# A gate tile's matmuls cut 13 to 3 instead of 11 to 5 around the second score pair, and a second buffer for its tanh

## Chip, cores and metric

The kernel runs on all 8 cores of one Trainium2 chip, one copy of the program on each, with no exchange between them. The metric is the device time of the slowest core in microseconds (us).

## What is computed

One layer of a decoder. Ten projections of a normed input come from one matrix. Branch A is grouped-query attention over a window of 128 earlier positions. Branch B is a short gated convolution. Each is multiplied by its SiLU gate and projected, and both are merged by sigmoid gates:

```python
xn = _rms_norm(h, norm_w)
p = jnp.einsum('ntd,de->nte', xn, w_in)
q, k, v, z_a, b, c, hc, z_b, g_a, g_b = jnp.split(p, _split_points(), axis=-1)
q = _rope(_rms_norm(q.reshape(n, t, N_HEADS, HEAD_DIM), q_norm_w), pos)
k = _rope(_rms_norm(k.reshape(n, t, N_KV_HEADS, HEAD_DIM), k_norm_w), pos)
o_a = attend(q, k, v, sinks)
u = jnp.where(valid[None, :, None], c * hc, 0)
u_ext = jnp.concatenate([conv_prefix.astype(u.dtype), u], axis=1)
o_b = b * _causal_conv(u_ext, conv_w)
br_a = jnp.einsum('nte,ed->ntd', o_a * jax.nn.silu(z_a), w_proj_a)
br_b = jnp.einsum('nte,ed->ntd', o_b * jax.nn.silu(z_b), w_proj_b)
mixed = jax.nn.sigmoid(g_a) * br_a + jax.nn.sigmoid(g_b) * br_b
return h + jnp.einsum('ntd,de->nte', mixed, w_out), k, v, u_ext
```

The prompt has 16384 positions, the samples 128 sequences of 8 new positions with a cache of 128 keys each. The width is 1024, with 16 heads of 64 and 4 heads for keys and values. Weights are float32 in memory and bfloat16 in the matmuls.

## The kernel before

**Tiles.** Each core has 2048 prompt positions (16 blocks of 128), 16 sample sequences (one block, SAMPLE) and a halo block with the 128 positions ahead of its own. The normed input stands transposed in xnT, [128, 8, 2304] in bfloat16: partitions hold 128 of the 1024 channels, the second index the eight groups of channels, the columns the positions. Columns 2048 to 2175 are the samples, 2176 to 2303 the halo.

**Stages.** First x is normed and transposed while the first convolution tiles run. Then the projections of q, k and v run among more convolution tiles, then attention among the last convolution tiles and the first merge tiles, then merge tiles alone, and last the output projection.

**Order of the work.** make_plan writes one list of events, and each engine's program walks through it and issues its part of each event. So each engine's order is fixed when the program is built, and engines meet by semaphores alone. Attention is a sequence of 34 steps i (a block u and one of two groups of heads, gp). A step has the events S0, FA, S1, FB and then one to three convolution or merge events (B, M, M4), with PV of step i-1 among them:

- S0 and S1: two matmuls each, 64 rows against 512 query columns, into the two banks of SC (L577; the samples' cached keys in L570). S1 writes the banks that S0 wrote, so it waits for s_exp, the exponential of S0.
- FA and FB: one gate tile f = i + 3, that is 256 channels of z_a for 256 positions, 16 matmuls of 256 columns into bank 4 or 7 (L596). FA waits for s_zg, the gating of tile f - 2, which used the same bank. FA_SHARE = 11 of the 16 stand in FA, the other 5 in FB. Tiles 0 and 1 are the samples' and have 32 matmuls of 128 columns. They are issued ahead of step 0, where there are no score pairs.
- B: eight matmuls of 512 columns for one of the four parts c, h, z_b and b of a convolution tile (L536). M: eight for one of the four parts of a merge tile (L676). M4: a merge tile of the samples (L637).
- PV: 16 matmuls of 65 columns, probabilities against values (L626). They wait for the mask.

**ScalarE** in a step: the exponential of S0 into PT (L832), the exponential of S1, the tanh of the gate tile from its bank into th (L839), and then what the step's B or M events want: an eviction into cbuf (L733), the convolution's last tap into ybuf (L755), tanh for the merge (L855, L858). The tanh waits for s_za (the 16 matmuls are done) and for s_zg of tile f - 1, since th is one buffer.

**VectorE** in a step: the mask of step i-1 (L888), gating of a tile, za = (th + 1) x bank (L994), the product of attention's output with its gate into qT (L978), which waits for the transposing DMA on SP's queue (s_onb to s_oT), then the taps and products of the convolution (L902 to L961) or of the merge (L1001 to L1017), and the row sums, their reciprocal and the normalisation of PV (L1150 to L1157). For the first tile of each half (every fourth) the gating stands behind the product into qT.

Of the kernel before, what the change touches and what calls it, by code (L numbers as in the profile page):

```python
# [53 lines left out]
NF = 2 + 32  # L54
LEAD = 3
RING = 8
FA_SHARE = 11
Q_SMALL = 0.6
Q_FULL_TILES = (4 + Q_SMALL) * (Q_J - PRE_J) - 2.2

# [140 lines left out]
def build_program():  # L201
# [42 lines left out]
    def sb(name, off, shape, dt=F32):  # L244
        return nc.alloc_sbuf_tensor_at("s_" + name, shape, dt, offset=BASE + off)
# [5 lines left out]
    with contextlib.ExitStack() as st:  # L251
# [75 lines left out]
        za = [sb("za%d" % i, R2 + (32896, 16384)[i], [128, 8, 256]) for i in range(2)]  # L327
        za_s = sb("za_s", 129216 + 2 * 2048, [128, 8, 128])
        PT = [sb("PT%d" % i, R2 + 41088 + 4096 * i, [128, 2, 2, 512], BF16) for i in range(2)]
        th = sb("th", R2 + 49280, [128, 512])  # L330

        oT = [sb("oT%d" % i, R2 + (16384, 24576)[i // 2] + 1024 * (i % 2), [128, 4, 128], BF16) for i in range(4)]
        onb = [sb("onb%d" % i, R2 + 51328 + 1024 * i, [128, 4, 128], BF16) for i in range(2)]
# [364 lines left out]
        def scalar_program(e):  # L698
# [12 lines left out]
            for ev in plan:  # L711
# [60 lines left out]
                elif ev[0] == "Q":  # L772
                    t = ev[1]
                    if t == 0:
                        e.preload_act_table_set("natural_log_exp_and_others")
                    if t < NQ:
                        n = t
                        kind, u = QITEMS[n]
                        w = n_heads(n) * 64
                        acc = bank(Q_BANK[n % 4])  # L780
                        e.wait_ge(s_qmm, n + 1)
                        if n >= 2:
                            e.wait_ge(s_ssum, n - 1)
                        e.activation(out=sq[n % 2][:, 0:w], in_=acc[:, 0:w], func=AF.Square).then_inc(s_sq, 1)  # L784
                        if kind == "kv":
                            if n == 0:
                                e.wait_ge(s_ones, 1)
                            if u in (15, SAMPLE):
                                if u == 15:
                                    e.wait_ge(d_kv[SAMPLE], 32 * NSEQ)  # L790
                                e.copy(out=vf[:], in_=acc[:, 256:512]).then_inc(s_vf, 1)
                            e.copy(out=V65[:, u, :, 0:64],
                                   in_=acc[:, 256:512].rearrange("p (g d) -> p g d", d=64)).then_inc(s_v, 1)
                    n = t - 2
                    if 0 <= n < NQ:
                        nh = n_heads(n)
                        e.wait_ge(s_ssum, n + 1)
                        if n >= 2:
                            e.wait_ge(s_qn, n - 1)
                        e.activation(out=rq[n % 2][:, 0:nh], in_=ssq[n % 2][:, 0:nh], func=AF.Ln, bias=EPS,  # L800
                                     scale=1.0 / 64).then_inc(s_qln, 1)
                        e.wait_ge(s_qln, n + 1)
                        e.activation(out=rq[n % 2][:, 0:nh], in_=rq[n % 2][:, 0:nh], func=AF.Exp,  # L803
                                     scale=-0.5).then_inc(s_rq, 1)
                    n = t - 3
                    if 0 <= n < NQ and QITEMS[n][0] != "kv":
                        e.wait_ge(s_rs, n + 1)
                        e.wait_ge(s_rq, n + 1)
                        e.wait_ge(d_qT[n % NQB], 16 * (n // NQB))
                        for h in range(8):  # L810
                            ins = e.activation(out=qb[n % NQB][:, h * 64:(h + 1) * 64], in_=qr[n % 3][:, h * 64:(h + 1) * 64],  # L811
                                               func=AF.Copy, scale=rq[n % 2][:, h:h + 1])
                        ins.then_inc(s_qn, 1)
                elif ev == ("S0", -LEAD):
                    e.preload_act_table_set("exp_and_others")
                    e.wait_ge(d_kv[15], 32)
                    e.wait_ge(d_const, 64)
                    e.activation(out=esink[:], in_=esink[:], func=AF.Exp)
                    e.activation(out=esink_s[:], in_=esink_s[:], func=AF.Exp).then_inc(s_es, 1)
                elif ev[0] in ("S0", "S1") and 0 <= ev[1] < NS:  # L820
                    i, kb = ev[1], int(ev[0][1])
                    e.wait_ge(s_sc, 2 * i + kb + 1)
                    if i >= 2:
                        e.wait_ge(s_pv, i - 1)
                    p = PT[i % 2][:, kb, :, :]
                    if STEPS[i][0] == SAMPLE and kb == 1:
                        for g2 in range(2):
                            ins = e.activation(out=p[:, g2, :].rearrange("p (s c t) -> p c s t", c=4, t=8),
                                               in_=SC[:, g2, :].rearrange("p (c s t) -> p c s t", c=4, t=8),
                                               func=AF.Exp, scale=0.125)  # L830
                    else:
                        ins = e.activation(out=p, in_=SC[:], func=AF.Exp, scale=0.125)  # L832
                    ins.then_inc(s_exp, 1)
                elif ev[0] == "FB" and fill_of(ev[1]) is not None:
                    f = fill_of(ev[1])
                    e.wait_ge(s_za, f + 1)
                    if f >= 1:
                        e.wait_ge(s_zg, f)
                    e.activation(out=th[:], in_=bank(ZA_BANK[f % 2]), func=AF.Tanh, scale=0.5).then_inc(s_th, 1)  # L839
                elif ev[0] == "M4":  # L840
                    j = ev[1]
                    e.wait_ge(s_ms, j + 1)
                    if j > 0:
                        e.wait_ge(s_mixs, j)
                    e.activation(out=sgs[:].rearrange("p a b -> p (a b)"), in_=merge_bank(*ev)[:, 0:256],
                                 func=AF.Tanh, scale=0.5).then_inc(s_ss, 1)
                elif ev[0] == "M" and ev[1] < NM and ev[2] in (0, 2):
                    _, m, ty = ev
                    if m == 0:
                        e.wait_ge(s_ob, NB)  # L850
                    if m >= 2:
                        e.wait_ge(s_mix, m - 1)
                    if ty == 0:
                        e.wait_ge(s_ga, m + 1)
                        e.activation(out=sga[m % 2][:], in_=merge_bank(*ev), func=AF.Tanh, scale=0.5).then_inc(s_sa, 1)  # L855
                    else:
                        e.wait_ge(s_gb, m + 1)
                        e.activation(out=sgb[m % 2][:], in_=merge_bank(*ev), func=AF.Tanh, scale=0.5).then_inc(s_sb, 1)  # L858


        def vector_program(e):
# [119 lines left out]
            def gate_tile(f):  # L981
# [5 lines left out]
                else:  # L987
# [3 lines left out]
                    elif half == 1:  # L991
                        e.wait_ge(s_gate, 2)
                    dst = za[half % 2][:, 2 * jp:2 * jp + 2, :].rearrange("p a b -> p (a b)")
                e.scalar_tensor_tensor(out=dst, in0=th[:], scalar=1.0, in1=bank(ZA_BANK[f % 2]), op0=ALU.add,  # L994
                                       op1=ALU.mult).then_inc(s_zg, 1)

            def gate_a(m):
# [411 lines left out]
```

## Time and profile before

| | |
|---|---|
| runs of the kernel, us | 799.63 (median of 3; 795.59 to 886.15) |
| profiled execution, slowest core, span | 796.8 us (the page gives no other time for it) |
| span of the other cores | 788.9 to 796.4 us |
| TensorE busy | 749.3 us, 94% |
| VectorE busy | 478.4 us, 60% |
| ScalarE busy | 377.2 us, 47% |

The span is from the first to the last instruction of one core in one execution. A busy time is a union of an engine's instructions; matmuls overlap, so that eight matmuls of 512 columns are busy for 1.89 us although the last starts 1.51 after the first. Where one core's rows are shown it is core 3, the slowest.

### The profile page before, as it was taken

Reading aid. Unit: us, or ns where it says so; the run is one execution under the profiler, and the core shown is the slowest. Engines: PE = TensorE matmul, PEld = TensorE weight load, DVE = VectorE, ACT = ScalarE, POOL = GpSimd, SP = SyncE. Lnnn points to the kernel's source line nnn. Section 1 sums busy time; section 2 is a strip of 40 time slices with the busy share of each in tenths; the row PEclk is TensorE's granted clock in tenths of the full one; section 3 lists DMA queues with packets and bytes.
Section 4 is the critical chain, followed back from the end, with each engine's and each line's share of the span. In section 5 each row is a group of like instructions: output and inputs, shape, how many; then the busy total and the mean of one; then the engine's idle time right before and its main releaser. Section 6 shows DMA issues by size and latency. Waiting matters only on the chain.

```text
span 796.8 us, 15342 instructions; the slowest of 8 cores (788.9 to 796.8 us)
## 1 busy us (share of the span) xinstructions
PE 749.3 (94%) x4804; PEld 384.1 (48%) x4804; DVE 478.4 (60%) x789; ACT 377.2 (47%) x901; POOL 94.5 (12%) x193
## 2 busy tenths in 40 slices
PE   1689999999999999999999999998999999999998
PEld 1444454454444444356555666664444444444443
DVE  1456576987978878756887676676422333223343
ACT  3566545458988988955655554454111111111000
POOL 2312236010101001100000111112111111100000
PEclk9999999999999999999999999999999999999999
DMA  8846661192627526680233444456633339500973
GB/s 202 202 135 134 134 98 33 21 148 54 105 65 113 96 57 107 109 111 10 53 52 50 74 81 74 74 81 88 113 54 54 53 61 209 94 8 28 331 288 145
DMA packets 72623, 79.66 MB, mean 100 GB/s; under 512 B 47648, under 2 KB 48288, under 8 KB 71904
## 3 DMA queue, kind: packets, MB, share of 16 engines
q0 software_dynamic: 17968, 35.32, 28.9%
q1 hardware_dynamic: 54576, 43.37, 20.9%
q8 instruction: 40, 0.66, 0.3%
q14 instruction: 39, 0.32, 0.1%
HBM read 93.78 MB, written 13.51 MB: 135 GB/s over the span
## 4 chain that ended last, share of the span: by engine, by line
PE 79%; DMA 6%; DVE 5%; ACT 4%; issue 4%; POOL 0%; SPq 0%; DVEq 0%; ACTq 0%; POOLq 0%
PE p_pair L676 26%; PE p_pair L536 24%; PE p_pair L553 10%; PE p_pair L693 7%; PE p_pair L596 6%; DMA s_oT<-s_onb 4%; DMA s_xbuf<-xin 2%; PE p_pair L577 2%; PE p_pair L637 1%; PE p_pair L626 1%; ACT s_qb L811 1%; PE p_pair L513 1%; DVE s_xnb L864 1%; ACT s_PT L832 0%; DVE s_PT L888 0%
## 5 line engine op out<-in xcount | busy, mean ns | idle before, releaser
L536 PE MATMUL p_pair<-s_xnT,s_ring 128*128 128x512 bf16 (+2 forms) x1280 | 255.1, 352 | 8.1 <-DVE s_gbuf L917 3.2
L536 PEld LDWEIGHTS p_pair<-s_xnT,s_ring 128*128 128x128 bf16 x1280 | 117.0, 100 | 129.3 <-issue 14.7
L676 PE MATMUL p_pair<-s_xnT,s_ring 128*128 128x512 bf16 x512 | 122.4, 383 | 3.2 <-DVE s_sgb L1008 3.2
L553 PE MATMUL p_pair<-s_wqkv,s_xnT 128*128 128x512 bf16 x416 | 98.1, 379 | 0.0
L832 ACT ACTIVATE s_PT<-p_pair 128x1024 bf16<-128x1024 f32 x66 | 67.6, 1024 | 42.7 <-PE p_pair L577 40.9
L676 PEld LDWEIGHTS p_pair<-s_xnT,s_ring 128*128 128x128 bf16 x512 | 50.0, 98 | 61.3 <-issue 5.3
L1209 POOL DMA_DIRECT2D s_ring<-w_g x64 | 33.9, 539 | 327.7 <-PE p_pair L637 129.9
L596 PE MATMUL p_pair<-s_xnT,s_wza 128*128 128x256 bf16 (+1 forms) x576 | 70.7, 268 | 1.1 <-DVE s_za L994 1.1
L811 ACT ACTIVATE s_qb<-s_qr,s_rq 128x64 bf16<-128x64 f32 x272 | 68.6, 335 | 0.3 <-ACT s_rq L803 0.3
L553 PEld LDWEIGHTS p_pair<-s_wqkv,s_xnT 128*128 128x128 bf16 x416 | 40.4, 98 | 47.2
L1008 DVE SCALAR_TENSOR_TENSOR s_sgb<-s_sgb,p_pair 128x512 f32<-128x512 f32 x32 | 21.9, 686 | 67.9 <-PE p_pair L676 67.9
L676 PE MATMUL p_pair<-s_obT,s_ring 128*128 128x512 bf16 x256 | 60.5, 379 | 0.7 <-DVE s_sga L1001 0.7
L676 PE MATMUL p_pair<-s_qT,s_ring 128*128 128x512 bf16 x256 | 60.5, 379 | 0.0
L596 PEld LDWEIGHTS p_pair<-s_xnT,s_wza 128*128 128x128 bf16 x576 | 48.8, 98 | 19.9 <-issue 14.7
L858 ACT ACTIVATE s_sgb<-p_pair 128x512 f32<-128x512 f32 x32 | 19.1, 597 | 81.7 <-PE p_pair L676 81.7
L855 ACT ACTIVATE s_sga<-p_pair 128x512 f32<-128x512 f32 x32 | 19.1, 598 | 76.9 <-PE p_pair L676 76.9
L693 PE MATMUL p_pair<-s_wo,s_mix 128*128 128x512 bf16 x256 | 55.4, 379 | 0.0
L1001 DVE SCALAR_TENSOR_TENSOR s_sga<-s_sga,p_pair 128x512 f32<-128x512 f32 x32 | 21.9, 686 | 46.7 <-PE p_pair L676 46.7
L784 ACT ACTIVATE s_sq<-p_pair 128x512 f32<-128x512 f32 (+1 forms) x52 | 26.9, 518 | 38.0 <-PE p_pair L553 38.0
L864 DVE SCALAR_TENSOR_TENSOR s_xnb<-s_xbuf,s_rsx,s_nwb 128x1024 bf16<-128x1024 f32 x18 | 23.1, 1283 | 35.5 <-POOL s_rsx L1231 26.9
L1187 DVE SCALAR_TENSOR_TENSOR s_xo<-p_pair,s_xo 128x512 f32<-128x512 f32 x34 | 23.5, 692 | 34.4 <-PE p_pair L693 34.4
L902 DVE SCALAR_TENSOR_TENSOR s_ybuf<-s_ubuf,s_convw,s_ybuf 128x512 f32<-128x512 f32 x28 | 21.0, 750 | 36.2 <-ACT s_ybuf L755 36.2
(111 smaller groups left out, 888.7 us busy)
## 6 DMA issues: line engine op xcount, KB each, us to landing
s_ring<-w_g POOLq DMA_DIRECT2D x64, 256.0 KB, 5.4
s_xbuf<-xin SPq DMA_DIRECT2D x18, 512.0 KB, 6.7
s_xo<-xin SPq DMA_DIRECT2D x17, 512.0 KB, 8.1
y<-s_xo SPq DMA_DIRECT2D x34, 256.0 KB, 3.8
s_ring<-w_b POOLq DMA_DIRECT2D x32, 256.0 KB, 6.2
s_wqkv<-w_qkv POOLq DMA_DIRECT2D x6, 512.0 KB, 9.0
s_wza<-w_za POOLq DMA_DIRECT2D x8, 256.0 KB, 7.2
s_wo<-w_o POOLq DMA_DIRECT2D x2, 1024.0 KB, 13.9
```

The source lines that it names most:

```text
L536: ins = e.matmul(o, lhsT=ring[ch % RING][:, kk, :], rhs=xnT[:, kk, c0:c0 + width], start=(kk == 0), stop=(kk == 7))
L553: ins = e.matmul(bank(Q_BANK[t % 4]), lhsT=xnT[:, k, ucol(u)], rhs=wqkv[w % 2][:, k, :], start=(k == 0), stop=(k == 7))
L596: ins = e.matmul(bank(ZA_BANK[f % 2])[:, j * w:(j + 1) * w], lhsT=wza[j0 + j][:, k, :], rhs=xnT[:, k, c0:c0 + w], start=(k == 0), stop=(k ...
L676: ins = e.matmul(merge_bank(*ev), lhsT=ring[ch % RING][:, k, :], rhs=(xnT, qT, xnT, obT)[ty][:, k, c0:c0 + 512], start=(k == 0), stop=(k = ...
L693: ins = e.matmul(bank(n % 8), lhsT=mix_of(u)[:, k, :], rhs=wo[:, k, h * 512:(h + 1) * 512], start=(k == 0), stop=(k == 7))
L784: e.activation(out=sq[n % 2][:, 0:w], in_=acc[:, 0:w], func=AF.Square).then_inc(s_sq, 1)
L811: ins = e.activation(out=qb[n % NQB][:, h * 64:(h + 1) * 64], in_=qr[n % 3][:, h * 64:(h + 1) * 64], func=AF.Copy, scale=rq[n % 2][:, h:h ...
L832: ins = e.activation(out=p, in_=SC[:], func=AF.Exp, scale=0.125)
L864: e.scalar_tensor_tensor(out=xnb[i % 2][:], in0=xbuf[i % 4][:], scalar=rsx[i % 2][:, 0:1], in1=nwb[:], op0=ALU.mult, op1=ALU.mult).then_in ...
L1001: e.scalar_tensor_tensor(out=sga[m % 2][:], in0=sga[m % 2][:], scalar=1.0, in1=merge_bank("M", m, 1), op0=ALU.add, op1=ALU.mult).then_inc( ...
L1187: e.scalar_tensor_tensor(out=xv, in0=bank(n % 8), scalar=0.5, in1=xv, op0=ALU.mult, op1=ALU.add).then_inc(s_ya, 1)
L1209: e.dma_start(out=ring[ch % RING][:].rearrange("p k n -> p (k n)"), in_=src).then_inc(d_ring[ch % RING], 16)
```

## The change

FA_SHARE becomes 13. And the tanh gets a second place. th[0] is the buffer that was there, seen as 8 pieces of 64 numbers. th[1] is the halo's columns of xnT (2176 to 2303), which hold 8 x 128 bfloat16 numbers in each partition, read as 8 x 64 float32. Their last reader is the samples' convolution tile (7, 0), ahead of the first tanh that is written there. The tanh of tile f now goes to th[f % 2] and waits for the gating of tile f - 2 instead of f - 1. Output, th and bank are passed in pieces of 64 in both instructions.

```diff
-FA_SHARE = 11
+FA_SHARE = 13
...
-        th = sb("th", R2 + 49280, [128, 512])
+        th_a = sb("th", R2 + 49280, [128, 512])
+        th = [th_a[:].rearrange("p (k d) -> p k d", d=64), xnT[:, :, 2176:2304].bitcast(F32)]
...
                     e.wait_ge(s_za, f + 1)
-                    if f >= 1:
-                        e.wait_ge(s_zg, f)
-                    e.activation(out=th[:], in_=bank(ZA_BANK[f % 2]), func=AF.Tanh, scale=0.5).then_inc(s_th, 1)
+                    if f >= 2:
+                        e.wait_ge(s_zg, f - 1)
+                    e.activation(out=th[f % 2], in_=bank(ZA_BANK[f % 2]).rearrange("p (k d) -> p k d", d=64),
+                                 func=AF.Tanh, scale=0.5).then_inc(s_th, 1)
...
-                e.scalar_tensor_tensor(out=dst, in0=th[:], scalar=1.0, in1=bank(ZA_BANK[f % 2]), op0=ALU.add,
+                e.scalar_tensor_tensor(out=dst.rearrange("p (k d) -> p k d", d=64), in0=th[f % 2], scalar=1.0,
+                                       in1=bank(ZA_BANK[f % 2]).rearrange("p (k d) -> p k d", d=64), op0=ALU.add,
                                        op1=ALU.mult).then_inc(s_zg, 1)
```

TensorE in one attention step before: a score pair (L577), FA (L596 on weights wza 111 and 112), the second score pair, FB, and the first convolution matmul (L536).

```order
520 L577 MATMUL p_pair<-s_qT,s_KT 128x512 [waits s_exp]
521 L577 MATMUL p_pair<-s_qT,s_KT 128x512
522 L596 MATMUL p_pair<-s_xnT,s_wza_111 128x256 [waits s_za_gate]
523 L596 MATMUL p_pair<-s_xnT,s_wza_111 128x256 x7
524 L596 MATMUL p_pair<-s_xnT,s_wza_112 128x256 x3
525 L577 MATMUL p_pair<-s_qT,s_KT 128x512 [waits s_exp]
526 L577 MATMUL p_pair<-s_qT,s_KT 128x512
527 L596 MATMUL p_pair<-s_xnT,s_wza_112 128x256 x5
528 L536 MATMUL p_pair<-s_xnT,s_ring_76 128x512 [waits s_u_done]
```

The same place after (each line number is one higher):

```order
520 L578 MATMUL p_pair<-s_qT,s_KT 128x512 [waits s_exp]
521 L578 MATMUL p_pair<-s_qT,s_KT 128x512
522 L597 MATMUL p_pair<-s_xnT,s_wza_111 128x256 [waits s_za_gate]
523 L597 MATMUL p_pair<-s_xnT,s_wza_111 128x256 x7
524 L597 MATMUL p_pair<-s_xnT,s_wza_112 128x256 x5
525 L578 MATMUL p_pair<-s_qT,s_KT 128x512 [waits s_exp]
526 L578 MATMUL p_pair<-s_qT,s_KT 128x512
527 L597 MATMUL p_pair<-s_xnT,s_wza_112 128x256 x3
528 L537 MATMUL p_pair<-s_xnT,s_ring_76 128x512 [waits s_u_done]
```

Two matmuls have moved from behind the second score pair to ahead of it. Waits and everything else stand where they stood.

ScalarE, two steps later, before: a tanh (L839), the eviction of a convolution part (L733), the exponentials of the next step (L832), a tanh, the exponentials of the step after, a tanh, a carry of two columns (L743).

```order
507 L839 ACTIVATE s_th<-p_pair 128x512 [waits s_za_mm,s_za_gate]
508 L733 COPY s_cbuf<-p_pair 128x512 [waits s_u_done,s_c_mm]
509 L832 ACTIVATE s_PT_123<-p_pair 128x1024 [waits s_scores,s_pv] x2
510 L839 ACTIVATE s_th<-p_pair 128x512 [waits s_za_mm,s_za_gate]
511 L832 ACTIVATE s_PT_122<-p_pair 128x1024 [waits s_scores,s_pv] x2
512 L839 ACTIVATE s_th<-p_pair 128x512 [waits s_za_mm,s_za_gate]
513 L743 COPY s_ubuf_89<-s_ubuf_88 128x2 [waits s_ob_done,s_tap0]
```

And after:

```order
508 L840 ACTIVATE s_xnT<-p_pair 128x8x64 [waits s_za_mm,s_za_gate]
509 L734 COPY s_cbuf<-p_pair 128x512 [waits s_u_done,s_c_mm]
510 L833 ACTIVATE s_PT_123<-p_pair 128x1024 [waits s_scores,s_pv] x2
511 L840 ACTIVATE s_th<-p_pair 128x512 [waits s_za_mm,s_za_gate]
512 L833 ACTIVATE s_PT_122<-p_pair 128x1024 [waits s_scores,s_pv] x2
513 L840 ACTIVATE s_xnT<-p_pair 128x8x64 [waits s_za_mm,s_za_gate]
514 L744 COPY s_ubuf_89<-s_ubuf_88 128x2 [waits s_ob_done,s_tap0]
```

The order is the same. Every second tanh now writes s_xnT (the halo's columns) instead of s_th, and the number that it waits for in s_za_gate is one lower, which these rows do not print.

## Rows read from the trace of the kernel before

**Rows 1.** The page, sections 1 and 4: busy time and the chain that ended last.

```profile
PE 749.3 (94%) x4804; PEld 384.1 (48%) x4804; DVE 478.4 (60%) x789; ACT 377.2 (47%) x901; POOL 94.5 (12%) x193
...
PE 79%; DMA 6%; DVE 5%; ACT 4%; issue 4%; POOL 0%; SPq 0%; DVEq 0%; ACTq 0%; POOLq 0%
```

**Rows 2.** Timeline of core 3, 440:452: start us, us, engine, line, tiles; in brackets idle before.

```profile
447.76 1.89 PE L676 MATMUL p_pair<-s_qT,s_ring 128*128 128x512 bf16 x8
...
449.58 0.39 PE L577 MATMUL p_pair<-s_qT,s_KT 64*128 64x512 bf16 x2
...
449.91 1.37 PE L596 MATMUL p_pair<-s_xnT,s_wza 128*128 128x256 bf16 x11
450.13 1.02 ACT L832 ACTIVATE s_PT<-p_pair 128x1024 bf16<-128x1024 f32 x1 [2.00 <-PE p_pair L577]
...
451.30 0.39 PE L577 MATMUL p_pair<-s_qT,s_KT 64*128 64x512 bf16 x2
```

**Rows 3.** Waits of 346:557: engine, tile, line, awaited; us in total, times, longest.

```profile
ACT s_th L839 <- DVE s_za L994: 17.1, 13, 2.7
...
PE p_pair L577 <- ACT s_PT L832: 2.1, 4, 0.7
```

**Rows 4.** Timeline of core 3, TensorE, steps at 499 and 511.

```profile
499.48 1.37 PE L596 MATMUL p_pair<-s_xnT,s_wza 128*128 128x256 bf16 x11
501.15 0.39 PE L577 MATMUL p_pair<-s_qT,s_KT 64*128 64x512 bf16 x2 [0.30 <-ACT s_PT L832]
...
511.30 1.37 PE L596 MATMUL p_pair<-s_xnT,s_wza 128*128 128x256 bf16 x11
512.79 0.39 PE L577 MATMUL p_pair<-s_qT,s_KT 64*128 64x512 bf16 x2
```

**Rows 5.** Timeline of core 3 around 409.

```profile
408.28 0.39 PE L577 MATMUL p_pair<-s_qT,s_KT 64*128 64x512 bf16 x2
...
408.93 0.60 ACT L839 ACTIVATE s_th<-p_pair 128x512 f32<-128x512 f32 x1 [2.40 <-DVE s_za L994]
...
408.98 1.36 PE L596 MATMUL p_pair<-s_xnT,s_wza 128*128 128x256 bf16 x11 [0.31 <-DVE s_za L994]
...
409.89 1.04 ACT L832 ACTIVATE s_PT<-p_pair 128x1024 bf16<-128x1024 f32 x1
...
411.08 0.39 PE L577 MATMUL p_pair<-s_qT,s_KT 64*128 64x512 bf16 x2 [0.73 <-ACT s_PT L832]
```

**Rows 6.** Timeline of core 3 around 455.

```profile
454.00 0.69 DVE L978 TENSOR_TENSOR s_qT<-s_oT,s_za 128x512 bf16<-128x512 bf16 x1 [3.50 <-DMA s_oT<-s_onb]
...
455.63 1.36 PE L596 MATMUL p_pair<-s_xnT,s_wza 128*128 128x256 bf16 x11 [0.75 <-DVE s_za L994]
...
457.72 0.39 PE L577 MATMUL p_pair<-s_qT,s_KT 64*128 64x512 bf16 x2 [0.73 <-ACT s_PT L832]
```

**Rows 7.** Groups by line: VectorE's gating of a tile and its product into qT.

```profile
L978 DVE TENSOR_TENSOR s_qT<-s_oT,s_za 128x512 bf16<-128x512 bf16 x32 | 22.0, 687 | 6.8 <-DMA s_oT<-s_onb 6.8
...
L994 DVE SCALAR_TENSOR_TENSOR s_za<-s_th,p_pair 128x512 f32<-128x512 f32 x32 | 21.8, 683 | 0.7
```

**Rows 8.** Timeline of core 3, two stretches with a convolution's z_b part.

```profile
379.59 0.60 ACT L839 ACTIVATE s_th<-p_pair 128x512 f32<-128x512 f32 x1
...
417.78 0.60 ACT L839 ACTIVATE s_th<-p_pair 128x512 f32<-128x512 f32 x1 [0.23 <-DVE s_za L994]
...
419.26 0.75 DVE L902 SCALAR_TENSOR_TENSOR s_ybuf<-s_ubuf,s_convh,s_ybuf 128x512 f32<-128x512 f32 x1 [0.97 <-ACT s_ybuf L755]
...
422.43 1.22 DVE L888 TENSOR_TENSOR s_PT<-s_PT,s_masks 128x2048 bf16<-128x2048 bf16 x1
...
423.90 0.64 PE L626 MATMUL p_pair<-s_V,s_PT 128*128 128x65 bf16 x16 [0.24 <-DVE s_PT L888]
```

**Rows 9.** All cores: span and mean granted TensorE clock.

```profile
core 1: 793.4 us, clock 1.000
...
core 3: 796.8 us, clock 0.996
```

## The prediction

> **What bounds the kernel now.** I read the page first, then the waits between 346 and 557 us, then single steps in the timeline. The page shows TensorE busy for 94% of the span and on 79% of the chain that ended last, VectorE at 60%, ScalarE at 47% [rows 1]. So what TensorE sits idle for counts nearly one to one, as long as VectorE does not become what it waits for. The edit touches only the attention stage, which on core 3 runs from about 360 to 552 us. It has 34 steps. In each, TensorE issues a score pair (S0), the first part of a gate tile (FA, 256-column matmuls), the second score pair (S1), the rest of the gate tile (FB), and then convolution or merge matmuls with the attention's P·V among them. 31 steps have both an FA and an S1, and two of these belong to the sample block, where I take the gain as nothing.
>
> One plain step [rows 2]: S0 starts at 449.58, FA at 449.91, the exponential of S0 at 450.13 and takes 1.02, S1 starts at 451.30. S1 waits for that exponential, since it overwrites the bank. Is TensorE idle there? Gate matmuls start 0.109 apart (11 of them run 1.37 with the last one's own 0.28). The eight matmuls of 512 columns before S0 start 0.216 apart ((1.89 - 0.38)/7), so they need 1.73, yet S0 comes 1.82 after the first of them: about 0.10 is lost at this change to 64-row matmuls, though S0 waits for nothing there. FA to S1 takes 1.39. Eleven matmuls need 1.21 (the first starts 0.12 apart) and the change of shape 0.10, together 1.305. The rest, **0.085 us, is the wait for the exponential.**
>
> The list of waits confirms where the large ones are: S1 or S0 waited visibly only 4 times, 2.1 us in all, and ScalarE's tanh waited 17.1 us in 13 places for VectorE's gating of the tile before, which frees the single th [rows 3]. The tanh's row is mostly idleness of an engine with time to spare, except where an exponential stands behind the tanh.
>
> A rule of the Trainium skill bears on the 0.10: TensorEngine Tiling (Array Packing), section Key Properties, says that changing the tiling mode drains TensorE. The 0.10 ahead of S0 agrees with that. By the rule 0.10 of each 0.18 stays; without it the whole 0.18 would be a wait, and the change would win the second rival's sum below.
>
> **Part 1: 13 instead of 11 matmuls before S1.** Nothing is added or removed. Two matmuls (0.218) move from FB to FA. FA plus the change of shape then takes 1.305 + 0.218 = 1.52, longer than the 1.39 that the exponential needs. S1 starts 0.13 later than now, does not wait, and the step as a whole is 0.085 shorter. A larger wait shrinks by up to 0.218. Of the 29 steps, 23 are plain: 23 x 0.085 = 1.96. Three have FA to S1 at 1.49 to 1.50, a wait of 0.19 (the one at 511.30 stands for those at 388.34 and 529.63): 3 x 0.19 = 0.57. The one at 499.48 takes 1.67, a wait of 0.37, of which 0.22 goes [rows 4].
>
> **Part 2: a second buffer for the tanh.** At 408 the tanh starts only at 408.93, behind VectorE's gating, and the eviction and the exponential of S0 stand behind it: the exponential starts at 409.89 although S0 started at 408.28 (in the plain step 0.55 after it). S1 comes at 411.08, 2.10 after FA: a wait of 0.79 [rows 5]. The same shows at 455.63 and 457.72, 2.09 apart [rows 6]. With two buffers the tanh follows the exponential before it and S0's exponential starts at about 408.85, so both waits go: 2 x 0.79 = 1.58. FA's own late start (0.31 and 0.75 waited for gating) stays, because FA still needs the gating of two tiles back to free its PSUM bank, and at 454.00 VectorE had waited 3.50 for a transposing DMA [rows 5, 6]. What the new place costs: the tanh and the gating now go through pieces of 64 numbers with gaps. No row has this form. The nearest are VectorE's contiguous gating at 683 ns and the piecewise product into qT at 687 [rows 7]; so between 0 and 0.01 us, and I take 0. Only every second tile uses it. A gain from the new form I exclude, as the piecewise row is not shorter. No DMA is moved, and no queue is passed.
>
> Gross gain: 1.96 + 0.57 + 0.22 + 1.58 = 4.33.
>
> **What is late next.** In the steps with a convolution's z_b part, VectorE is the limit for two steps. The chain is S1, its exponential, the tanh, ybuf on ScalarE, the first tap on VectorE at 419.26 (which waited 0.97 for ybuf), then VectorE without a real pause to the mask at 422.43 and P·V at 423.90, which waited 0.24 for the mask, and on to P·V of the next step [rows 8]. TensorE's gains inside that stretch are given back. Three such stretches: from 376.3 to 385.7, 393.0 to 409.0 and 414.3 to 428.9, with 2 + 3 + 3 = 8 plain waits in them: 8 x 0.085 = 0.68 lost. The chain itself moves: S1 is 0.13 later. In the last two the tanh's wait of 0.23 for gating [rows 8] goes, a net 0.10 earlier each, 0.20 gained. In the first the tanh followed its exponential with no wait, at 379.59 [rows 8], so that stretch ends 0.13 later. From 444.1 to 455.6 the transposing DMA sets the pace and covers two more plain waits, 0.17.
>
> Net: 4.33 - 0.68 + 0.20 - 0.13 - 0.17 = **3.55 us**. After 557 us nothing is changed, TensorE is the limit, and the gain is carried to the end. The profiled execution spans 796.8 [rows 9], so I expect 793.3. The page gives no other time for that execution. The median of the runs, 799.63, lies 2.8 above the span, and I take the same distance: **796.1 us**, 0.44% less. A measurement of this kernel tells about 2% from no change, which is 16 us.
>
> **Rivals.**
> 1. The cut does nothing: S1's 0.085 has a cause other than the exponential (semaphore and issue time that moves with it). For it: the list of waits books only 4 waits of S1 or S0. Against: the interval 1.39 is the same whatever precedes, as a fixed chain of exponential would make it. Only part 2 pays, 1.6: 798.0.
> 2. The whole gap goes, the 0.10 with it: 29 x 0.10 = 2.8 more, 6.4 in all, 793.3. Against: the 0.10 ahead of S0 without any wait [rows 2].
> 3. Slower: S1's exponential is 0.13 later in every step, and with it the mask, the tanh and all that ScalarE and VectorE do behind. If VectorE's chain from tap to mask has no pause in any step, each step is 0.13 longer and none of the waits pays: 29 x 0.13 = 3.8, 803.4. It decides from the point at which P·V waits for the mask in every step. For it: the stretch in [rows 8]. Against: VectorE at 60% of the span, and in the merge steps the mask that starts well before its P·V; the tanh's waits in [rows 3] also leave the chain.
> 4. Another core or another DMA pattern sets the end. Core 3 is slowest now at 796.8 and a mean clock of 0.996, core 1 took 793.4 at 1.000 [rows 9]. A clock short by 0.004 of 796.8 is 3.2 us, which a shift in phase may take away or give to another core. With the 3.2 gone beside my gain: 792.9. With them added to another core and my gain: 799.3.
>
> **How the numbers follow.** My forecast (a gain of 2.5 to 4.6) 0.62, rival 1 0.12, rival 2 0.05, rival 3 0.06, rival 4 0.15, in halves up and down. Taking in rivals 1, 2 and 4 and half the distance to rival 3, the range is 791 to 801. None of the cases reaches 16 us. For something that no row shows I leave 0.01 on the faster side and 0.03 on the slower, 0.96 for within 2%.
>
> **What would show it.** In the new profile a plain step should have FA x13, S1 1.52 after FA's start (not 1.39), and FB x3, with S0 to the end of FB 0.085 shorter. The wait of TensorE's S1 for ScalarE should fall from 2.1 us to the 0.15 left near 499. ScalarE's wait of tanh for gating should fall from 17.1 to under 3. FA's two waits for gating should stay. P·V near 423.9 should wait slightly longer than 0.24. S1 to the exponential stays at 0.55. I am wrong if S1 still comes a fixed time after the last FA matmul larger than 0.21, if P·V waits appear in merge steps, or if gating of the odd tiles takes more than 0.70.

## The result

| | before | changed |
|---|---|---|
| time, us, median of the runs | 797.87 (7 runs, from 794.4) | 793.61 (7 runs, from 791.48) |
| ratio, 95% interval | | 0.9955 [0.9936, 0.9974] |
| profiled execution, slowest core | 796.8 (core 3) | 793.6 (core 2) |
| mean span of the eight cores | 792.4 | 788.4 |

The change makes the kernel 0.45% faster. That is less than the 2% by which a run of this kernel is told from no change, but the interval excludes 1. Medians contain disturbed runs; the ratio leaves them out. Later the changed kernel was run again on another occasion, with 0.995 [0.9931, 0.9969].

The page of the changed kernel, slowest core, sections 1 and 4 (line numbers are one or more higher than before: 578 for the score pairs, 597 for gate tiles, 833 and 840 for the exponential and the tanh, 996 for gating):

```profile
span 793.6 us, 15341 instructions; the slowest of 8 cores (782.9 to 793.6 us)
...
PE 747.6 (94%) x4804; PEld 383.1 (48%) x4804; DVE 478.5 (60%) x789; ACT 375.3 (47%) x901; POOL 94.5 (12%) x193
...
PE 80%; DVE 5%; DMA 4%; issue 4%; ACT 4%; SPq 0%; POOL 0%; DVEq 0%; ACTq 0%; POOLq 0%
```

TensorE is busy 747.6 us instead of 749.3 with 4804 matmuls in both, VectorE as long as before: nothing was taken out. One plain step on core 0, the counterpart of [rows 2], TensorE's rows of the timeline:

```profile
444.34 1.89 PE L677 MATMUL p_pair<-s_qT,s_ring 128*128 128x512 bf16 x8
446.16 0.39 PE L578 MATMUL p_pair<-s_qT,s_KT 64*128 64x512 bf16 x2
446.49 1.59 PE L597 MATMUL p_pair<-s_xnT,s_wza 128*128 128x256 bf16 x13
448.01 0.39 PE L578 MATMUL p_pair<-s_qT,s_KT 64*128 64x512 bf16 x2
448.33 0.50 PE L597 MATMUL p_pair<-s_xnT,s_wza 128*128 128x256 bf16 x3
```

FA now has 13 matmuls and FB 3. S1 comes 1.52 after FA's start (448.01 - 446.49) where it came 1.39. From S0 to S1 it is 1.85, where it was 1.72 in [rows 2]. Yet from S0 of one step to S0 of the next a plain merge step is 0.087 shorter. The change of shape is seen again: 1.82 from the first of eight 512-column matmuls to S0.

Waits between 340 and 557 us, core 0, against [rows 3] (the tanh is now booked under both its tiles):

```profile
ACT s_th L840 <- PE p_pair L597: 2.9, 1, 2.9
PE p_pair L627 <- DVE s_PT L890: 2.2, 5, 1.1
...
ACT s_xnT L840 <- PE p_pair L597: 1.2, 1, 1.2
...
PE p_pair L578 <- ACT s_PT L833: 0.3, 1, 0.3
...
PE p_pair L597 <- DVE s_za L996: 0.3, 1, 0.3
```

No row of the tanh waiting for VectorE is left, where it was 17.1 us in 13 places. The 2.9 and 1.2 are waits for TensorE, one each. Score pairs wait 0.3 us, once, in the last steps, from step 31 on, where no gate tile is left to stand between them.

The place of [rows 5], on core 0 of the changed kernel:

```profile
404.40 0.59 ACT L840 ACTIVATE s_xnT<-p_pair 128x512 f32<-128x512 f32 x1
...
406.13 0.39 PE L578 MATMUL p_pair<-s_qT,s_KT 64*128 64x512 bf16 x2
...
406.67 1.02 ACT L833 ACTIVATE s_PT<-p_pair 128x1024 bf16<-128x1024 f32 x1 [0.51 <-PE p_pair L578]
...
406.83 1.58 PE L597 MATMUL p_pair<-s_xnT,s_wza 128*128 128x256 bf16 x13 [0.32 <-DVE s_za L996]
...
408.34 0.10 PEld L578 LDWEIGHTS p_pair<-s_qT,s_KT 64*128 64x128 bf16 x2 [0.21 <-issue]
```

The tanh starts at 404.40, right behind its exponential, and no longer behind gating. S0's exponential starts 0.54 after S0 (406.67 - 406.13), where it was 1.61. FA's own wait of 0.32 stays as forecast. S1 comes 1.51 after FA, where it was 2.10.

And the two forms of gating, with pieces of 64 numbers, the counterpart of [rows 7] (core 2):

```profile
L996 DVE SCALAR_TENSOR_TENSOR s_za<-s_th,p_pair 128x512 f32<-128x512 f32 x16 | 10.9, 684 | 0.7
L996 DVE SCALAR_TENSOR_TENSOR s_za<-s_xnT,p_pair 128x512 f32<-128x512 f32 x16 | 10.9, 680 | 0.0
...
L840 ACT ACTIVATE s_xnT<-p_pair 128x512 f32<-128x512 f32 x17 | 10.1, 592 | 1.2 <-PE p_pair L597 1.2
L840 ACT ACTIVATE s_th<-p_pair 128x512 f32<-128x512 f32 x17 | 10.1, 592 | 2.9 <-PE p_pair L597 2.9
```

684 and 680 ns against 683, and the tanh 592 against 595 before: the gaps between the pieces cost nothing.

**Where the time is, step by step.** Each score pair's start is in the trace, so the stage can be laid out by steps. Worked out from these starts, the time from step 0 to step 31 (S0 to S0), in us by core. A column "steps 0 to 14" runs from the S0 of step 0 to the S0 of step 14:

| | steps 0 to 14 | step 17 | steps 18 to 31 | 0 to 31, shortest and longest core |
|---|---|---|---|---|
| before | 76.42 to 76.46 | 6.69 to 8.21 | 78.31 to 78.32 | 177.96, 179.47 |
| changed | 74.79 to 74.95 | 6.60 to 10.21 | 76.68 to 76.69 | 174.32, 178.09 |

The rest, from step 14 to step 17, is three steps that are 0.09 shorter each. On every core steps 0 to 14 and 18 to 31 agree to 0.2 us, so these two columns tell tenths of a microsecond, which the total does not. On cores where no gate tile waits for a DMA the stage is 3.5 to 3.6 us shorter (core 7 before 177.96, cores 0, 5 and 7 after 174.48, 174.32 and 174.39). Between the two cores 0 and 7, step by step: 0.03 to 0.09 gained in plain steps, 0.10 lost from the start of step 3 to that of step 5, 0.21 gained from 6 to 9 and again from 10 to 13, 0.80 in step 9, 0.37 in step 24, 0.19 each in steps 5, 26 and 29.

Step 17 is another matter. There FA waits for gating, and gating stands behind VectorE's product into qT, which waits for the transposing DMA that turns step 13's output. Core 2 of the changed kernel, counterpart of [rows 6]:

```profile
442.62 2.12 POOL L1212 DMA_DIRECT2D s_ring<-w_g  x4 [18.15 <-PE p_pair L638]
...
444.39 14.78 SPq L473 DMA_TRANSPOSE s_oT<-s_onb  x3
...
453.86 0.39 PE L578 MATMUL p_pair<-s_qT,s_KT 64*128 64x512 bf16 x2
...
454.59 0.69 DVE L980 TENSOR_TENSOR s_qT<-s_oT,s_za 128x512 bf16<-128x512 bf16 x1 [4.63 <-DMA s_oT<-s_onb]
455.38 0.69 DVE L996 SCALAR_TENSOR_TENSOR s_za<-s_th,p_pair 128x512 f32<-128x512 f32 x1
...
456.22 1.76 PE L597 MATMUL p_pair<-s_xnT,s_wza 128*128 128x256 bf16 x13 [1.97 <-DVE s_za L996]
...
457.91 0.10 PEld L578 LDWEIGHTS p_pair<-s_qT,s_KT 64*128 64x128 bf16 x2 [0.39 <-issue]
```

Four loads of the ring leave from 442.62 on, together. The transposing DMA is issued at 444.39, and VectorE gets its result at 454.59 after 4.63 idle. By the landing times in the trace the last of the four loads lands at 454.0 and the transposing DMA at 454.43. It is so on every core of the changed kernel: it lands 0.3 to 0.5 behind the last of the four loads. FA starts 2.36 after S0 instead of 0.32. FA's extra wait was 0 to 0.8 us before the change and 0 to 2.0 after it, in one execution each, and it falls on other cores each time.

Behind that wait core 2 has another loss. Its windows (us busy and number of instructions by engine, then the granted clock, the DMA share and GB/s):

```profile
453.00:456.00 3.00, 1.25 (x21) 0.72 (x18) 1.31 (x3) 1.62 (x2) 0.00 (x0) 1.00 0.44 45
456.00:459.00 3.00, 2.78 (x18) 1.74 (x19) 2.72 (x7) 0.32 (x1) 0.00 (x0) 0.75 0.00 0
459.00:462.00 3.00, 3.00 (x20) 1.36 (x19) 1.24 (x3) 1.19 (x2) 0.00 (x0) 0.68 0.22 44
462.00:465.00 3.00, 3.00 (x52) 2.61 (x49) 2.16 (x5) 0.71 (x2) 0.32 (x1) 1.00 0.02 5
```

TensorE has stood idle for 1.97 ahead of FA, and then its granted clock falls to 0.75 and 0.68 of full speed, a mean over stretches at 2.4 and at 1.2 GHz. The S1 pair at 457.91 takes 0.61 instead of 0.39, and the eight 512-column matmuls from 459.07 take 2.80 instead of 1.89. So of step 17's 10.21 us 6.60 are the step, 2.0 the wait for the transposed output, and some 1.6 the lower clock. Cores 1 and 6 have a wait of the same 2.0 and keep the full clock. Before the change the same fall of the clock stood at the end of attention on cores 3 and 4, behind stalls of TensorE of 3.2 and 3.5 us (granted clock 0.52 and 0.59 from 555 to 558 us); their part behind step 31 is 255.8 and 255.7 where a core without it takes 251.8.

So the slowest cores are not the same story as the stage. Core 3 before: 361.5 to step 0, 179.5 to step 31, 255.8 behind. Core 2 after: 362.7, 178.1, 252.9. Only 1.4 of the 3.2 us between them lie in the stage, and the 255.8 and the 178.1 each contain a stretch at the lower clock. Over all eight cores the means moved by 0.2, 3.0 and 0.8 us.

### The profile page after: what moved, and what is told of

The parts are those of the page before. It is cut to its first block, busy times and chain, and to the rows that moved or that the text cites. A ratio compares the mean times of both kernels' runs of the same rounds, so it can differ in the third digit from the quotient of the medians.

```text
span 793.6 us, 15341 instructions; the slowest of 8 cores (782.9 to 793.6 us)
## 1 busy us (share of the span) xinstructions
PE 747.6 (94%) x4804; PEld 383.1 (48%) x4804; DVE 478.5 (60%) x789; ACT 375.3 (47%) x901; POOL 94.5 (12%) x193
## 4 chain that ended last, share of the span: by engine, by line
PE 80%; DVE 5%; DMA 4%; issue 4%; ACT 4%; SPq 0%; POOL 0%; DVEq 0%; ACTq 0%; POOLq 0%
PE p_pair L677 26%; PE p_pair L537 24%; PE p_pair L554 10%; PE p_pair L694 7%; PE p_pair L597 7%; DMA s_oT<-s_onb 2%; DMA s_xbuf<-xin 2%; PE p_pair L578 2%; PE p_pair L627 2%; PE p_pair L638 1%; ACT s_qb L812 1%; DVE s_xnb L866 1%; PE p_pair L514 1%; DVE s_PT L890 1%; ACT s_ybuf L756 0%
## 5 line engine op out<-in xcount | busy, mean ns | idle before, releaser
L537 PE MATMUL p_pair<-s_xnT,s_ring 128*128 128x512 bf16 (+2 forms) x1280 | 255.6, 353 | 8.1 <-DVE s_gbuf L919 3.2
```

Source lines behind the costliest of these rows:

```text
L537: ins = e.matmul(o, lhsT=ring[ch % RING][:, kk, :], rhs=xnT[:, kk, c0:c0 + width], start=(kk == 0), stop=(kk == 7))
```

## Experiments

All measures are as in the table above. The times are ratios to the kernel before, with their intervals.

**The two parts alone.** The first keeps the old buffer and its wait, the second the old cut:

```diff
 FA_SHARE = 13
-        th = [th_a[:].rearrange("p (k d) -> p k d", d=64), xnT[:, :, 2176:2304].bitcast(F32)]
+        th = [th_a[:].rearrange("p (k d) -> p k d", d=64)] * 2
...
-                    if f >= 2:
-                        e.wait_ge(s_zg, f - 1)
+                    if f >= 1:
+                        e.wait_ge(s_zg, f)
```

> Only the cut: 13 matmuls ahead of the second score pair, one buffer for the tanh. Measured from the first score matmul of step 0 to the first score pair of step 31 on a core whose gate tiles wait for no DMA: 177.96 us before, 174.48 with the whole change (3.48 less). Theory (the plain waits of 0.085 are the exponential's, the large wait near 408 is the single buffer's): every wait shrinks by at most 0.218, so 3.1 gross, less 0.68 for the eight plain waits that VectorE's chain covers and less 0.13 for the one stretch that ends later: 2.3 gained, 175.7, and the wait near 408 stays at about 0.6. Rival (the cut does nothing, only the buffer pays): 0 to 0.2 gained. Time against before: 0.997 by the theory, 1.000 by the rival.

```diff
-FA_SHARE = 13
+FA_SHARE = 11
```

> Only the second tanh buffer, the cut stays at 11. Same measure. Theory: the plain steps keep S1 1.39 after FA (wait 0.085); the wait of 0.80 near 408 goes; VectorE's chain in two of the three z_b stretches starts up to 0.33 earlier, since the tanh no longer waits for gating, of which 0.33 and about 0.15 pay: 1.3 to 1.5 gained, 176.5. Rival (the buffer is worth all but the cut's share is nothing): 3.5 gained, 174.5. Time against before: 0.998 by the theory, 0.9955 by the rival.

**Two other cuts**, with both buffers: FA_SHARE = 12, and 15.

> Both parts, but the cut at 12. Same measure. Theory: one matmul more (0.109) already covers the plain wait of 0.085, so plain steps show no wait; the three waits of 0.19 leave 0.08 each; S1 is 0.02 instead of 0.13 later, so each of the three z_b stretches ends 0.11 earlier than with 13. Together -0.25 and +0.33: 3.4 to 3.6 gained, as with 13. Rival (the second exponential's place decides every step): 0.11 more in each of 29 steps, 6.6 gained.

> Both parts, the cut at 15: one matmul stays behind the second score pair, which comes 0.22 later than with 13. Same measure. Theory: only the three z_b stretches feel it, 0.22 each: 2.8 gained, 175.15, and no waits for the mask in merge steps. Rival (slower: S1's exponential stands on the chain of every step): 0.22 in each of 29 steps, 6.3 lost against 13, so 2.8 slower than before, 180.8. Time against before: 0.9965 by the theory, 1.0035 by the rival.

| | ratio | S0 to S1, plain step | steps 0 to 14 | step 17 | steps 18 to 31 |
|---|---|---|---|---|---|
| before (11, one) | 1 | 1.71 | 76.42 to 76.46 | 6.69 to 8.21 | 78.31 to 78.32 |
| 13, one buffer | 0.9972 [0.9953, 0.9991] | 1.85 | 75.79 to 75.98 | 6.94 to 8.82 | 76.83 to 76.84 |
| 11, two | 0.9985 [0.9961, 1.001] | 1.71 | 74.82 to 74.89 | 6.69 to 7.68 | 78.03 to 78.04 |
| 12, two | 0.9966 [0.9949, 0.9983] | 1.74 | 74.55 to 74.56 | 6.60 to 8.30 | 76.84 to 76.85 |
| 13, two (changed) | 0.9955 [0.9936, 0.9974] | 1.85 | 74.79 to 74.95 | 6.60 to 10.21 | 76.68 to 76.69 |
| 15, two | 0.9947 [0.9927, 0.9967] | 2.06 | 75.47 to 75.52 | 6.60 to 7.88 | 76.70 |

The times cannot order the last three, the columns can. What follows:

- The plain wait is the exponential's. One matmul more, 0.109, is enough to remove the wait of 0.085: with 12, S1 moves by only 0.03, and steps 18 to 31 take 76.85 instead of the 78.04 of 11 matmuls with the same two buffers. That excludes rival 1, and so do the 1.5 us that the cut alone gains there. The 0.10 that stays ahead of S1 excludes rival 2. From step 0 to 31 the kernel with 12 gains 3.7 us (core 3, 177.96 to 174.26), 3.4 to 3.6 expected.
- Rival 3 (S1's exponential stands on the chain of every step) is excluded by 15 matmuls. S1 is another 0.21 later in each step, and steps 18 to 31 take 76.70, as with 13. Steps 0 to 14 take 0.5 to 0.7 more, and the z_b stretches take it all: 0.21 each from step 6 to 9 and from 10 to 13, 0.13 to 0.22 from 3 to 5. Together 2.9 us are gained (core 0, 175.02), 2.8 expected. Its own rows from a merge step on core 0 show that S1's exponential waits for its scores alone and P·V for nothing:

```profile
446.14 0.10 PEld L578 LDWEIGHTS p_pair<-s_qT,s_KT 64*128 64x128 bf16 x2 [0.42 <-issue]
...
446.47 1.81 PE L597 MATMUL p_pair<-s_xnT,s_wza 128*128 128x256 bf16 x15
446.69 1.02 ACT L833 ACTIVATE s_PT<-p_pair 128x1024 bf16<-128x1024 f32 x1 [2.00 <-PE p_pair L578]
...
448.21 0.39 PE L578 MATMUL p_pair<-s_qT,s_KT 64*128 64x512 bf16 x2
...
448.76 1.02 ACT L833 ACTIVATE s_PT<-p_pair 128x1024 bf16<-128x1024 f32 x1 [1.04 <-PE p_pair L578]
...
450.38 0.65 PE L627 MATMUL p_pair<-s_V,s_PT 128*128 128x65 bf16 x16
...
450.96 0.10 PEld L578 LDWEIGHTS p_pair<-s_qT,s_KT 64*128 64x128 bf16 x2
```

- The two parts pay in different places. The buffer alone gains 1.6 us in steps 0 to 14, as much as both together (1.5 to 1.6), and 0.27 in steps 18 to 31. The cut alone gains 0.5 and 1.5. In steps 0 to 14 the cut adds nothing to the buffer (74.82 with 11, 74.79 to 74.95 with 13): what it gains in single steps it gives back in the z_b stretches. I expected the buffer alone to gain 1.3 to 1.5 and it was 1.9 (core 0, 177.96 to 176.05). The cut alone was expected at 2.3. It was 2.0 on core 2, which had 6.94 in step 17, and 2.4 if that step is set to 6.60.
- In the single-buffer kernel the large wait is still there. Rows of core 2, 13 matmuls and one buffer:

```profile
405.62 0.39 PE L578 MATMUL p_pair<-s_qT,s_KT 64*128 64x512 bf16 x2
...
406.27 0.60 ACT L840 ACTIVATE s_th<-p_pair 128x512 f32<-128x512 f32 x1 [2.27 <-DVE s_za L996]
...
406.32 1.58 PE L597 MATMUL p_pair<-s_xnT,s_wza 128*128 128x256 bf16 x13 [0.32 <-DVE s_za L996]
...
407.23 1.04 ACT L833 ACTIVATE s_PT<-p_pair 128x1024 bf16<-128x1024 f32 x1
...
408.41 0.39 PE L578 MATMUL p_pair<-s_qT,s_KT 64*128 64x512 bf16 x2 [0.51 <-ACT s_PT L833]
```

The tanh waited 2.27 for gating, S0's exponential starts 1.61 after S0, and S1 waits 0.51. With 11 matmuls and two buffers, core 0, S1 follows FA by 1.29 and waits for nothing:

```profile
405.02 0.10 PEld L578 LDWEIGHTS p_pair<-s_qT,s_KT 64*128 64x128 bf16 x2
...
405.57 1.02 ACT L833 ACTIVATE s_PT<-p_pair 128x1024 bf16<-128x1024 f32 x1 [0.42 <-PE p_pair L578]
...
405.73 1.36 PE L597 MATMUL p_pair<-s_xnT,s_wza 128*128 128x256 bf16 x11 [0.32 <-DVE s_za L996]
...
407.02 0.10 PEld L578 LDWEIGHTS p_pair<-s_qT,s_KT 64*128 64x128 bf16 x2 [0.21 <-issue]
```

**The burst of loads.** A chunk is one load of 256 KB of weights into the ring. Chunks 40 and later, of the merge weights, all wait for the sample merge tile before them, and so leave four at a time. Here each also waits for the step in which the plan lists it:

```diff
+            step = -1
             for ev in plan:
+                if ev[0] == "S0":
+                    step = ev[1]
                 if ev[0] == "W":
+                    if ev[1] >= 40 and 0 <= step < NS:
+                        e.wait_ge(s_exp, 2 * step + 1)
                     load_w(ev[1])
```

> The changed kernel, but the weight loads of the merge (from chunk 40 on) also wait until the exponential of the step in which the plan lists them, so that four loads of 256 KB no longer leave together after a sample merge tile. Nothing is left out. Step 17 (from its first score matmul to that of step 18) took 6.60 to 10.21 us on the eight cores of the changed kernel, 6.69 to 8.21 before. Theory (the transposing DMA of step 13's output stands behind the burst of four loads that left 1.8 us before it): step 17 takes 6.6 to 6.9 on every core, the stage from step 0 to step 31 is 174.4 to 174.8 on every core, and the part behind it falls to 251.8 to 252.5 everywhere, since the wait at the end of attention has the same cause. Time against before: 0.993. Rival (the transposes are slow from the traffic of the other cores, not from the own core's burst): step 17 still spreads to 8 or 10 us, time as the changed kernel's, 0.9955. Slower side: a load that comes too late for its tile would show as a wait of TensorE for a ring buffer, over 1 us.

The second has the cut of 11 in the steps that begin a z_b stretch as well. The third is the kernel before with paced loads.

```diff
-                    cut = FA_SHARE * nj // 2
+                    cut = 11 if f in (6, 9, 13) else FA_SHARE * nj // 2
```

> As the paced kernel, and the cut is 11 in the three steps that begin a z_b stretch (steps 3, 6 and 10) and 13 in all others. Theory: there the second exponential starts 0.13 earlier than with 13, which VectorE's chain passes on, and the wait of 0.085 lies inside the stretch: 3 x 0.13 = 0.4 less than the paced kernel, 174.0 to 174.1 from step 0 to step 31. Rival (the stretch does not begin at that exponential): no difference from the paced kernel. The time of the slowest core will not tell 0.4 us.

> The kernel before with the paced loads alone (11 matmuls, one tanh buffer). Theory: step 17 falls to 6.69 on every core, the stage to 177.9 to 178.1 on every core, and the part behind it to about 252; 1 to 3 us less on the slowest core, 0.997 of before. Rival (the burst is not the cause): 1.000 and the same spread of step 17.

| | ratio | steps 0 to 14 | step 17 | steps 18 to 31 | behind step 31 |
|---|---|---|---|---|---|
| changed | 0.9955 [0.9936, 0.9974] | 74.79 to 74.95 | 6.60 to 10.21 | 76.68 to 76.69 | 251.8 to 253.2 |
| paced | 0.996 [0.9944, 0.9975] | 74.81 to 74.95 | 6.60 on all | 76.68 to 76.69 | 251.8 to 253.8 |
| paced, mixed cut | 0.9951 [0.9935, 0.9967] | 74.45 to 74.54 | 6.60 to 6.99 | 76.68 to 76.69 | 251.8 to 253.1 |
| before, paced | 1.0016 [1.0003, 1.0029] | 76.42 to 76.46 | 6.69 on all | 78.31 to 78.33 | 252.7 to 255.6 |

Step 17's wait is gone, but for up to 0.4 us on three cores of the mixed cut. The mixed cut gains the 0.4 us that it should. But the time did not follow. I had expected 0.993 for the paced kernel, and the kernel before with paced loads is not faster either (0.997 expected), rather slower. On two of its cores (0 and 5) TensorE's granted clock also fell at the end of attention, which is where 255.6 stands. The half of the theory that failed: the transposing DMA of step 13 got only a little shorter, and the end of attention took over. Core 2 of the paced kernel:

```profile
441.51 12.24 SPq L473 DMA_TRANSPOSE s_oT<-s_onb  x3
441.78 1.08 POOL L1212 DMA_DIRECT2D s_ring<-w_g  x2 [20.18 <-ACT s_PT L833]
...
448.26 0.69 DVE L980 TENSOR_TENSOR s_qT<-s_oT,s_za 128x512 bf16<-128x512 bf16 x1 [1.20 <-DMA s_oT<-s_onb]
...
448.33 0.53 POOL L1212 DMA_DIRECT2D s_ring<-w_g  x1 [5.46 <-ACT s_PT L833]
```

Two loads leave just behind it where four left ahead of it, and it takes 6.8 us from the end of its input to VectorE's product (6.3 to 8.0 on the cores where VectorE waits), where it was 7.7 to 10.3. Step 17 no longer waits because that is just early enough. And the product after step 32's transposing DMA now finds VectorE idle for 1.5 to 4.2 us on all eight cores, where it was at most 0.5 in the changed kernel.

One more kernel paces only chunks 40 to 63, with the mixed cut, beside the changed kernel on the same chip:

> As the kernel with paced loads and mixed cut, but only chunks 40 to 63 are paced; 64 and later leave as in the changed kernel. Theory: pacing the last group moved its loads by some 3 us onto the transposing DMA of the last but one step (an idle of 2 to 4 us on VectorE there, 0 to 0.5 in the changed kernel); without it the part behind step 31 is 251.8 to 252.3 on every core and the stage to step 31 stays at 174.0 to 174.1. Slowest core about 789.5, time against before 0.993 to 0.994. Rival (the end's wait has nothing to do with which loads are paced): the part behind step 31 stays at 252 to 253.5, as in the kernel that paces all.

> The changed kernel once more, on the same chip as the one beside it. All theories: 174.4 us from step 0 to step 31 on a core without a DMA wait in step 17, up to 4 us more on others, and 0.9955 of before. The kernel that paces chunks 40 to 63 should be 1 to 3 us faster on the slowest core; a rival (the cores that wait in step 17 are seldom those that set the time) has both within 0.5 us.

| | ratio | steps 0 to 14 | step 17 | behind step 31 |
|---|---|---|---|---|
| paced 40 to 63, mixed cut | 0.9939 [0.9917, 0.9961] | 74.38 to 74.54 | 6.60 to 6.63 | 252.0 to 253.9 |
| changed, again | 0.995 [0.9931, 0.9969] | 74.89 to 74.95 | 6.60 to 10.62 | 251.8 to 252.7 |

The wait at the end is still there (1.5 to 3.9 idle at step 32's product), as the rival had it. But the edit did not separate the two. Chunk 63 is the last that is paced, and it still leaves right ahead of 64 to 67. The changed kernel on core 7 and this one on core 3:

```profile
544.14 2.12 POOL L1212 DMA_DIRECT2D s_ring<-w_g  x4 [10.97 <-PE p_pair L638]
...
552.79 0.69 DVE L980 TENSOR_TENSOR s_qT<-s_oT,s_za 128x512 bf16<-128x512 bf16 x1
```

```profile
544.60 1.19 POOL L1212 DMA_DIRECT2D s_ring<-w_g  x2 [3.34 <-ACT s_PT L833]
546.04 1.58 POOL L1212 DMA_DIRECT2D s_ring<-w_g  x3 [0.25 <-issue]
...
556.28 0.69 DVE L980 TENSOR_TENSOR s_qT<-s_oT,s_za 128x512 bf16<-128x512 bf16 x1 [2.38 <-DMA s_oT<-s_onb]
```

In the changed kernel 60 to 63 had left together 13 us earlier, and four loads stand ahead. In the other the first of the x2 is chunk 63, and five do. This goes through all traces. On 53 of the 56 cores in the seven executions without pacing four loads leave in the 7 us ahead of step 32's transposing DMA, and VectorE idles 0 to 1.1 behind it. On 30 of the 32 paced cores five leave there, and it idles 1.3 to 4.2. On all of these 83 cores the transposing DMA lands 0.3 to 0.7 behind the last of those loads. At step 13 it lands 0.3 to 0.5 behind the last of the four on all 56 cores without pacing. So what lengthens the wait at the end is most likely the paced chunk 63. No run leaves 60 to 63 alone and paces only the ones before, so this is read from the traces and not tested. Why five loads take until 4.4 to 7.6 us after the DMA's issue, where four take until 2.7 to 4.4, stays open.

Pacing takes up to 4 us from single cores in step 17 and gives part of it back at the end: the mean over the eight cores of the part behind step 31 is 252.4 and 252.0 in the changed kernel's two executions, 252.7 in the paced one, and 252.9 where only chunks 40 to 63 are paced. The two ratios of the last table are 0.9 us apart and their intervals overlap: neither the 1 to 3 us of the theory nor the rival's 0.5 is told, and no version was shown faster than the changed kernel.

## Why the prediction was right

The forecast was 0.44% less and it was 0.45%, inside the range. That the two agree so closely is luck: the interval runs from 0.26% to 0.64%, the slowest core was another one, and misses of opposite sign cancel (below). By its steps:

- **The plain wait of 0.085, two matmuls cover it.** Right in place and size: 0.08 to 0.09 per step, and with 12 matmuls as well.
- **The 0.10 at the change of shape stays.** Right. In the changed kernel S1 follows FA's start by 1.52: thirteen matmuls are 1.43, the other 0.09 to 0.10 is the change from 128-row to 64-row matmuls. The Trainium skill (TensorEngine Tiling (Array Packing), Key Properties) says that changing the tiling mode drains TensorE; the trace agrees, with 0.10 left although nothing is waited for.
- **The larger waits.** Steps 9, 5, 26 and 29 as forecast. Of step 24's 0.37 I kept 0.15, and all went. Before, S0 to S1 took 1.99 there: the exponential started 0.83 after S0, behind the short tanh of the merge (0.38), with 0.22 booked to "issue". With two buffers the exponential starts 0.55 after S0 and S1 comes at the plain 1.85 (13 matmuls) or 1.71 (11). With one buffer and 13 matmuls they are still 0.83 and 1.99. So it is the buffer that removes it; how is open, as the trace shows no wait for gating there.
- **VectorE's chain in the z_b stretches.** Right in place, off in size. The first stretch ended 0.10 later on core 0 (0.13 forecast), the other two 0.21 earlier (0.10 forecast). The term that was mis-sized is the tanh's wait for gating, 0.23 in [rows 8]. It really was 0.33. Before, the tanh started 1.25 after the exponential ahead of it (416.53 to 417.78 us). In the changed kernel it is 0.92 on every tanh of this part, since here an instruction of ScalarE starts 0.10 before the recorded end of the one ahead (1.02). The row counts idle time only. P·V's wait for the mask became a little shorter (0.24 to 0.21), where I expected longer.
- **The DMA stretch.** This is the step that failed. I had the transposing DMA keep its place relative to its own issue, FA's waits stay, and 0.79 go with the second large wait. On core 3 step 17 gave 0.09 of it (8.21 to 8.12): S1's wait went, and FA's own wait grew by as much. From step 14 to 18 I had 0.88 (three plain waits, 0.79, less 0.17), and it was 0.35. On core 3 FA's delay in step 17 grew from 0.82 to 1.53, on three other cores to 2.0, and vanished on core 5. The paced kernels show that these waits come from the four loads that leave ahead of the transposing DMA. Before the change, too, only four cores had the second large wait in full (S1 2.09 after FA), three had part of it (1.50 to 1.64) and one none (1.39). FA's waits vary from execution to execution by up to 2.4 us, and the stretch at the lower clock that followed one of them (core 2, and core 0 when the changed kernel ran again) adds some 1.6: together as much as the whole gain. My rival 4 had the clock in it, the forecast had not.
- **The sum.** On a core without that wait my steps give 2.9 us (4.33 less 0.79 for the second large wait, less 0.68, plus 0.20, less 0.13), and it was 3.48 (177.96 on core 7 before, 174.48 on core 0 after). The 0.6 between them are 0.22 from the tanh's wait, 0.15 from step 24, 0.06 from the sample steps, which I had taken at nothing, 0.03 from the first stretch, and 0.09 from step 17, which without the wait is one more plain step. On core 3 it was 179.47 to 175.99, 3.48 against 3.55 forecast: 0.53 too much from step 14 to 18 and 0.46 too little in the other steps, which cancel by chance.
- **Rivals.** 1 to 3 fell by the experiments. Rival 4 is true beside the forecast: the slowest core is another one (core 3 itself fell to 791.8, where I had 793.3), and 1.8 of the 3.2 us between the two profiled executions come from outside the stage. The changed kernel's median, 793.61, is near rival 2's 793.3 only because the kernel before also measured lower this time, 797.87 instead of 799.63. In rival 2's sum 29 x 0.10 is 2.9, not 2.8, and the five chances already add up to 1, without the 0.04 for what no row shows.

## What to carry to other kernels

Where an engine shortens a wait that returns in each step, lay out the stage by the starts of one recurring instruction and compare stretches. Tenths of a microsecond per stretch are told in one execution while the total drowns them. Fill such a wait with just as much work as it needs: beyond that, the later instruction delays everything behind it on the other engines, and the cost falls only where these are the limit (here three stretches, 0.21 each for two matmuls more). A second buffer is worth most where another instruction stands queued behind the one that waits for it. And before moving loads, look at what stands ahead of every short DMA in the stage: a load taken out of one burst can lengthen the next, as chunk 63 seems to have done here.

## What was not expected of the hardware

- A wait in a row is shorter than what its removal gives back where the engine starts an instruction before the end of the last: 0.23 us in the row, 0.33 in the start-to-start times.
- The transposing DMA from SBUF to SBUF took 2.4 us at best from issue to landing, and 7.0 to 10.4 when four loads of 256 KB had left from 1.8 us before it on. It then landed 0.3 to 0.5 behind the last of the four on all 56 cores. With none ahead of it and two just behind it, it took 4.7 to 8.4.
- On eight cores with the same program the stage without DMA waits took the same time to 0.2 us, but step 17 took 6.60 to 10.62, by a wait of 0 to 2.4 and, on some, a stretch at the lower clock.
- After 1.97 us of idle TensorE the granted clock fell on one core (0.68 at the lowest, in slices of 3 us) and not on two others that had stood as long, in the same execution. It cost some 1.6 us there.
